# A Mamba/attention mixer and a mixture of 32 experts: the sums of the experts turned to tokens on partitions, the router fed without the norm, four down tiles

## The edit

- **Sums.** `add_up` takes `putT` as the stationary and `o_slot` as the moving operand: four matmuls over 512 columns in place of eight over 256. The four banks hold y with tokens on partitions. They start with `b_dn` (4 matmuls) and with x itself (16 matmuls of `xT` with the identity), both ahead of the first gather. The factor g_f is multiplied into `o_slot`, now made by VectorE (`gain_rows`), and into `b_dn`. At the end ScalarE copies the four banks out; VectorE's eight operations and the 16 transposes are gone.
- **Router.** The logits come from x: the router's weights are scaled beforehand (`w_scaled`), the shift's part (`base`) goes into `b_router`, and the reciprocal root of a token's mean square (`row_rstd`) multiplies the logits and the entries of `pick`. Scale and shift of h are applied in ScalarE's copy of the gathered columns, 8 operations for 2. `top_sum` gives way to a replacement of the four best.
- **Beforehand.** `ffn_rows`, after `dt`, makes what this needs: 16 + 2 + 2 + 8 matmuls on TensorE and some 12 operations on VectorE, after `dta`. `b_ada` is added to the rows.
- **Down weights.** Four tiles, two per parity of the expert; the fourth lies where `hT` and `wide` were. SP's order becomes down(n+1), gate/up(n+1).
- **Small loads.** `norm_ffn` is loaded twice on its own, `b_ada` as 12 rows, `b_dn` at the start; `b_gu` waits only for `wo3`.
- **Memory.** `qk_raw` lies in `sc`, `probT2` in `idx`, `cbs` in `early`; `h_tok` and the smaller tiles of the experts stand in another order.

```diff
@@ start, POOL
-    add_rows(0, "norm_ffn", chunk(a["norm_ffn_2"][0]), 8)
-    add_rows(1, "b_ada", a["b_ada_2"].rearrange("o (c p) -> (o c) p", p=P), 48)
...
-    N_BCAST = 12
+    N_BCAST = 15
...
         pool.dma_start(rel_bias[:, :], a["rel_bias_2"]).then_inc(ev("bcast_in"), 16)
+        pool.dma_start(b_ada[:, :], a["b_ada_2"].rearrange("o (g n) -> (o g) n", g=12)).then_inc(ev("bcast_in"), 16)
+        with nc.allow_non_contiguous_dma(reason="1024 numbers"):
+            pool.dma_start(norm_ffn[:, :], a["norm_ffn_2"][0].rearrange("(c p) -> p c", p=P))\
+                .then_inc(ev("bcast_in"), 16)
+        pool.dma_start(norm_ffn_rows[:, :], a["norm_ffn_2"][0].rearrange("(p k) -> p k", k=KC))\
+            .then_inc(ev("bcast_in"), 16)
         pool.dma_start(w_router[:, :, :], a["w_router_2"][0].rearrange("(k p) n -> p k n", p=P))\
             .then_inc(ev("bcast_in"), 16)
-        pool.wait_ge(ev("h_ready"), 4 * (DEPTH + 2))
         pool.dma_start(b_dn[:, :], a["b_dn_2"][0]).then_inc(ev("b_dn_in"), 16)
+        read_out(pool, "wo3")
@@ modulation, VectorE
-        ch.after(dve.tensor_copy(mod_rows[:, :], psum[:, BANKS, :]), ev("mod_rows"))
+        ch.after(dve.tensor_copy(mod_rows[:, :], psum[:, BANKS, :]))
+        tt(mod_rows[0:12, :], mod_rows[0:12, :], b_ada[:, :], ALU.add, ev("mod_rows"))
@@ ffn_rows, TensorE, between dt and g0
+            bank = take("rows")
+            for k in range(KC):
+                lhs = mod_rows[:, k:512:KC]
+                for half in range(2):
+                    mm = pe.matmul(bank[half * HEAD:half * HEAD + HEAD, 12 * k:12 * k + 12], lhs,
+                                   K["mod_sum"][:, :], start=True, stop=True)
+            full(mm, "rows")
+            bank = take("gains")
+            for half in range(2):
+                mm = pe.matmul(bank[half * HEAD:half * HEAD + HEAD, :],
+                               K["mod_sum"][:, 10 + half:11 + half].broadcast_to([P, HEAD]), mod_rows[:, :],
+                               start=True, stop=True)
+            full(mm, "gains")
+            for half in range(2):
+                bank = take(f"gain{half}")
+                mm = pe.matmul(bank[0:NE, :], K["mod_sum"][:, 10 + half:11 + half].broadcast_to([P, NE]),
+                               mod_rows[:, :], start=True, stop=True)
+                full(mm, f"gain{half}")
+            bank = take("base")
+            for k in range(KC):
+                mm = pe.matmul(bank[:, 0:NE], modT[:, 24 + k:25 + k].broadcast_to([P, P]), w_router[:, k, :],
+                               start=(k == 0), stop=(k == KC - 1))
+            full(mm, "base")
@@ router, TensorE, after the wo products
-        norm_sums("f.", None)
...
+        pe.wait_ge(ev("w_scaled"), 1)
+        for c in range(KC):
+            if c % 2 == 0:
+                read_out(pe, f"wo{c // 2}")
+            q = slice(32 * (c % 4), 32 * (c % 4) + 32)
+            mm = pe.matmul(psum[q, banks["router"][0], 0:T], w_scaled[:, c, :], xT[:, c, :],
+                           start=(c < 4), stop=(c >= 4), skip_group_check=True)
...
+            for b in range(NB):
...
+                mm = pe.transpose(psum[:, banks[name][0], c % 4 * P:c % 4 * P + P], xT[:, c, b * P:(b + 1) * P],
+                                  ident[:, :])
...
+            if c % 2:
+                pe.wait_ge(ev("sq_d"), 4 * norm_sums.n + c // 2 + 1)
+                for c1 in (c - 1, c):
+                    q = slice(32 * (c1 % 4), 32 * (c1 % 4) + 32)
+                    mm = pe.matmul(psum[q, banks["squares"][0], 0:T], ones[:, 0:32], wide[:, c1, :],
+                                   start=(c1 < 4), stop=(c1 >= 4), skip_group_check=True)
+        full(mm, "squares")
+        bank = take("token")
+        read_out(pe, "squares")
+        for b in range(NB):
+            pe.matmul(bank[:, NB * NE + b:NB * NE + b + 1], wide[:, 1, b * P:(b + 1) * P], mean_ne[:, :],
+                      start=True, stop=True)
+        read_out(pe, "router")
+        for b in range(NB):
+            mm = pe.matmul(bank[:, b * NE:(b + 1) * NE], wide[:, 0, b * P:(b + 1) * P], K["fold_ne"][:, :],
+                           start=True, stop=True)
+        full(mm, "token")
@@ sums, TensorE
+                    mm = pe.matmul(psum[:, 2 * b + half, :], putT[r, side, b * P:(b + 1) * P], o_slot[r, :],
+                                   start=False, stop=False, skip_group_check=True)
...
+        for b in range(NB):
+            for half in range(2):
+                bank = psum[:, 2 * b + half, :]
+                pe.matmul(bank, gateT[:, b * P:(b + 1) * P], b_dn[:, 512 * half:512 * half + 512],
+                          start=True, stop=False, skip_group_check=True)
+                for i in range(4):
+                    pe.matmul(bank[:, i * P:(i + 1) * P], xT[:, 4 * half + i, b * P:(b + 1) * P], ident[:, :],
+                              start=False, stop=False, skip_group_check=True)
         pe.wait_ge(ev("picked"), 1)
-        gather(2)
+        gather(2, 6)
@@ router and gather, ScalarE
+        rows_of_tokens(0, 0)
         act.wait_ge(ev("top"), 1)
         for b in range(NB):
             ins = act.activation(rt[:, 5, b, :], rt[:, 2, b, :], ACT.Exp, bias=rsm[:, 20 + b:21 + b])
...
+        rows_of_tokens(0, 1)
+        rows_of_tokens(1, 0)
+        rows_of_tokens(1, 1)
         read("gateT", gateT[:, :], cols=slice(0, T), rows=slice(0, NE))
...
+                for k in range(4 * part, 4 * part + 4):
+                    ins = act.activation(hg[:, k, 0:width, :], bank[:, k % 4, 0:width, :], ACT.Identity,
+                                         bias=shift_rows[:, k:k + 1], scale=scale_rows[:, k:k + 1])
@@ down tiles, SP
+        for j in range(2):
+            sp.wait_ge(*slot_last[NG - RING + j])
+            load_gate_up(0, j)
+        sp.wait_ge(ev("mixed"), 4)
+        load_down(0, 0, 0)
+        load_down(0, 0, 1)
+        for j in range(2, 4):
+            sp.wait_ge(*slot_last[NG - RING + j])
+            load_gate_up(0, j)
+        load_down(1, 1, 0)
+        read_out(sp, "ht11")
+        read_out(sp, "token")
+        load_down(1, 1, 1)
+        next_gate_up(1, 1)
+        with sp.Fori(1, PAIRS) as i:
+            next_down(2 * i - 1, 2 * i, 0)
+            next_gate_up(2 * i, 2 * i)
+            next_down(2 * i, 2 * i + 1, 1)
+            next_gate_up(2 * i + 1, 2 * i + 1)
@@ o_slot, VectorE; the end, ScalarE
+            dve.wait_ge(ev("down_done1"), n + 1)
+            dve.tensor_tensor(o_slot[:, :], psum[:, 7, :], gain_rows[:, :], ALU.mult).then_inc(ev("o_slot"), 1)
...
+        act.wait_ge(ev("added"), extra + NE)
         for b in range(NB):
             for j in range(2):
-                act.wait_ge(ev("turned_out"), 2 * b + j + 1)
-                act.activation(h_tok[:, b, 512 * j:512 * j + 512], psum[:, 4 + 2 * b + j, :], ACT.Copy)\
+                act.activation(h_tok[:, b, 512 * j:512 * j + 512], psum[:, 2 * b + j, :], ACT.Copy)\
                     .then_inc(ev("out_rows"), 1)
```

More of the change, by code:

```diff
@@ L220, in mixer_moe_kernel @@
     cumq = sb("cumq", [P, NB * HB], where=first)
+    b_ada = sb("b_ada", [12, 512], where=first)
     x_stats = sb("x_stats", [P, NB, 2, 6], where=first)
@@ L261, in mixer_moe_kernel @@
     third = ExitStack()
-    h_tok = sb("h_tok", [P, NB, D], where=third)
-    w_down = sb("w_down", [P, 2, 4 * D], where=third)
-    b_dn = sb("b_dn", [NE, D], where=third)
-    b_gu = sb("b_gu", [4 * NE, 512], where=third)
     hg = sb("hg", [P, KC, 2, CAP], where=third)
@@ L275, in mixer_moe_kernel @@
     rt = sb("rt", [P, 8, NB, NE], where=third)
+    w_down_3 = sb("w_down", [P, 3, 4 * D], where=third)
+    w_down = [[w_down_3[:, 0, :], w_down_3[:, 1, :]], [w_down_3[:, 2, :], spare[:, :]]]
+    h_tok = sb("h_tok", [P, NB, D], where=third)
     rsm = sb("rsm", [P, 32], where=third)
+    row_rstd = sb("row_rstd", [P, NB], where=third)
+    four = sb("four", [P, NB, 8], where=third)
     pos = sb("pos", [P, NB, 4, NE], where=third)
@@ L1056, in todo_list, with expert @@
                 mm.then_inc(ev("todo_sum"), 1)
-        def expert(n, side, before, first=False, gather_after=None):
+        def expert(n, side, pair, before, first=False, gather_after=None):
             bias(side)
@@ L1075, in expert @@
                 if j == 0:
-                    if not first:
+                    if first:
+                        pe.wait_ge(ev("hg"), 2)
+                    else:
                         pe.wait_ge(ev("o_slot"), n)
@@ L1484, in _, with rows_of_tokens @@
         read("o2.1", q2[:, 2:4, :])
-        norm("f.", [f"wo{j}" for j in range(4)], lambda c: mix_scale[:, 8 + c:9 + c], lambda c: modT[:, 24 + c:25 + c], hT, 1)
+        exp_table()
+        for j in range(4):
+            r = slice(2 * j, 2 * j + 2)
+            read_out(act, f"wo{j}")
+            act.activation(wide[:, r, :], xT[:, r, :], ACT.Square).then_inc(ev("sq_d"), 1)
+        read("squares", wide[:, 1, :], cols=slice(0, T))
```

(10 more changed lines are left out.)

209 lines of the change are left out of this document (111 added, 98 removed).

## The program it belongs to

```python
mod = silu(c) @ w_ada + b_ada                    # 6 x 1024 numbers
sh_m, sc_m, g_m, sh_f, sc_f, g_f = split(mod, 6)
...
x = x + g_m * (mixed @ w_out)
h = rms(x, norm_ffn) * (1 + sc_f) + sh_f         # x / sqrt(mean(x*x) + eps) * norm_ffn
logits = h @ w_router + b_router                 # [256, 32]
gates = softmax(top_4(logits))
for e in experts:                                # for the tokens that chose e
    g, u = split(h[tokens] @ w_gu[e] + b_gu[e], 2)
    act = (min(g, 7) * sigmoid(1.702 * min(g, 7))) * (clip(u, -7, 7) + 1)
    y[tokens] += gate * (act @ w_dn[e] + b_dn[e])
x = x + g_f * y
```

## Baseline

| what | us |
|---|---|
| median of 3 executions | 1702.54 |
| the three | 1699.69, 1702.54, 1702.94 |
| the profiled execution, its own time | 1703.73 |
| its span, first to last instruction | 1701.9 |
| TensorE busy in the span | 1580.8 |
| VectorE, ScalarE, POOL busy | 394.1, 298.8, 19.5 |

### Its profile

The page is one execution under the profiler, slowest core; times in us unless marked ns, Lnnn a source line. Parts: engine busy times, 40 slices in busy tenths (PEclk is TensorE's granted clock), DMA queues, the critical chain, the costliest instruction groups (busy, mean ns, idle before and its releaser), DMA issues.

```text
span 1701.9 us, 19443 instructions
## 1 busy us (share of the span) xinstructions
PE 1580.8 (93%) x7907; PEld 921.5 (54%) x7907; DVE 394.1 (23%) x889; ACT 298.8 (18%) x584; POOL 19.5 (1%) x40
## 2 busy tenths in 40 slices
PE   7989999998999999979999999989999998999995
PEld 6858787785887778853343434333333333343332
DVE  2442113412444381122111111111111111111101
ACT  1324104223222431021011101110100101011010
POOL 4000000000000000000000000000000000000000
PEclk9999999998999999979999999999999999999998
DMA  9764644546322424359999999999999999999994
GB/s 266 177 219 162 225 171 159 191 145 236 131 100 75 149 99 148 128 178 403 427 427 428 429 428 429 428 429 428 429 428 429 429 427 429 428 429 428 429 428 177
DMA packets 83752, 515.04 MB, mean 303 GB/s; under 512 B 4872, under 2 KB 8248, under 8 KB 59128
## 3 DMA queue, kind: packets, MB, share of 16 engines
q1 hardware_dynamic: 82488, 513.43, 74.9%
q0 software_dynamic: 1184, 0.92, 0.7%
q10 hardware_dynamic: 32, 0.01, 0.0%
HBM read 511.20 MB, written 3.15 MB: 302 GB/s over the span
## 4 chain that ended last, share of the span: by engine, by line
PE 73%; DMA 19%; DVE 4%; ACT 3%; issue 1%; SPq 0%; DVEq 0%; ACTq 0%
PE psum L450 25%; PE psum L1033 20%; DMA ring<-in_w_gu 16%; PE psum L1102 9%; PE psum L1006 4%; PE psum L459 3%; DMA ring<-in_w_in 2%; PE psum L1016 2%; PE psum L1024 1%; PE psum L509 1%; PE psum L490 1%; PE psum L595 1%; ACT hiddenT L1515 1%; ACT hg L1504 0%; PE psum L484 0%
## 5 line engine op out<-in xcount | busy, mean ns | idle before, releaser
L1033 PE MATMUL psum<-ring,hg 128*64 128x512 f32 x2048 | 458.7, 596 | 21.5 <-DMA ring<-in_w_gu 21.5
L450 PE MATMUL psum<-hT,ring 128*128 128x256 f32 x1504 | 337.1, 384 | 4.7 <-ACT hT L1298 4.3
L450 PEld LDWEIGHTS psum<-hT,ring 128*128 128x128 f32 x1504 | 287.5, 193 | 52.9 <-issue 13.0
L1033 PEld LDWEIGHTS psum<-ring,hg 128*64 128x64 f32 x2048 | 139.0, 137 | 312.7 <-issue 267.6
L1102 PE MATMUL psum<-w_down,hiddenT 128*64 128x512 f32 x1024 | 229.2, 600 | 28.2 <-ACT hiddenT L1515 25.2
L1102 PEld LDWEIGHTS psum<-w_down,hiddenT 128*64 128x64 f32 x1024 | 74.9, 138 | 162.1 <-issue 162.1
L1959 DVE TENSOR_SCALAR gu<-psum 128x512 f32<-128x512 f32 x32 | 22.1, 692 | 529.3 <-PE psum L1033 529.3
L1511 ACT ACTIVATE hidden<-gu 128x512 f32<-128x512 f32 x32 | 20.2, 630 | 316.4 <-DVE gu L1959 316.4
L1006 PE MATMUL psum<-pick,h_tok 128*128 128x128 f32 x512 | 63.3, 284 | 2.9 <-DVE passes L1942 2.9
L459 PE MATMUL psum<-ring,hT 128*128 128x260 f32 (+2 forms) x192 | 60.4, 470 | 6.0 <-DMA ring<-in_w_in 6.0
L1006 PEld LDWEIGHTS psum<-pick,h_tok 128*128 128x128 f32 x512 | 60.3, 197 | 8.1 <-issue 5.0
(11 more groups left out here) (381 smaller groups left out, 1170.9 us busy)
## 6 DMA issues: line engine op xcount, KB each, us to landing
ring<-in_w_gu SPq DMA_DIRECT2D x128, 2048.0 KB, 22.6
w_down<-in_w_dn SPq DMA_DIRECT2D x64, 2048.0 KB, 20.8
ring<-in_w_in SPq DMA_DIRECT2D x24, 2048.0 KB, 8.8
ring<-in_w_ada SPq DMA_DIRECT2D x12, 2048.0 KB, 9.3
ring<-in_w_out SPq DMA_DIRECT2D x6, 2048.0 KB, 7.9
ring<-in_w_in SPq DMA_DIRECT2D x2, 2064.0 KB, 16.4
ring<-in_w_ssm_o SPq DMA_DIRECT2D x2, 2048.0 KB, 8.4
ring<-in_w_in SPq DMA_DIRECT2D x1, 2112.0 KB, 12.2
```

What stands on the lines that cost most here:

```text
L450: mm = pe.matmul(bank[0:m, c * T:(c + 1) * T], w[:, k, c0 + c * P:c0 + c * P + m], src[:, k, :], start=(i == 0), stop=(i == k_n - 1))
L1033: mm = pe.matmul(psum[half * CAP:(half + 1) * CAP, 4 + part, :], hg[:, k, side, :], w[:, c0:c0 + 512], start=False, stop=(k == KC - 1), sk ...
```

## Measured

About level: a run takes 0.3% more time than it did.

The kernel after takes 1705.61 us (median of 20 executions, 1702.82 to 1709.49), the one before 1700.76 in the same series (20, 1698.91 to 1702.94): a ratio of 1.003, 95% interval 1.0023 to 1.0036. It is slower by 4.9 us, where I forecast no change.

The account below looks back on a forecast made before the run. Experts were taken as bound by DMA bytes, ending a fixed distance after expert 0's first slot release. Terms 7.2 + 0.4 + 7.1 - 7.3 + 0 - 7.3 = +0.1 gave 1702.5 us, no change; range 1692 to 1710.

Parts of the forecast that it names:

- part 4: From the mixer through router and gather to expert 0's first released ring slot: earlier choice outweighs added products, -7.3 us.
- rival 3: Clock stays at half through `b_dn`, x and the gather: 8.9 us beyond the sum, 1711.4 us; chance 0.13.
- Part 3: The added products of `ffn_rows` on TensorE between `dt` and `g0`: +7.1 us.
- Part 1: The start: the small `norm_ffn` load, priced like `d_skip`, and `b_dn` hold up the weights' queue, +7.2 us.
- Rival 1: At the start, the small `norm_ffn` load is cheap: 7 us fall away, 1695.5 us; chance 0.20.
- Part 2: The modulation: adding `b_ada` to 12 rows ahead of the products, for one operation less, +0.4 us.
- Part 5: The experts' down tiles: two more tiles and SP's new order gain nothing, 0 us, bounds -9.8 and 0.
- the lookahead: Rival on the down tiles: 4.2 MB loaded before the first slot's release count, 1692.7 us; chance 0.07.
- Part 6: The tail: VectorE operations and transposes gone, TensorE's loop of empty passes becomes its last act, -7.3 us.

Follow-up runs that it names:

- no_x: The kernel after without the 16 products that put x into the sums, so the output lacks the residual; 1698.68 us (1 execution).
- no_b_dn: The kernel after without the four products of `b_dn` ahead of the gather, so the output lacks the down bias; 1698.52 us (1 execution).
- rows_late: The kernel after with the products of `ffn_rows` moved behind `g0` and `g1`; 1707.71 us, ratio to before 1.003.
- late_ffn: The kernel after with `b_ada`, both `norm_ffn` loads, `w_router` and `b_dn` issued only once the 2 MB bias write has landed; 1706.09 us, ratio to before 1.0027.
- down_late: The kernel after with SP's old order again, down tiles behind gate/up tiles and none loaded ahead; 1706.29 us, ratio to before 1.0029.
- before_again: The kernel before, unchanged, run for a second profile; 1702.38 us (1 execution).
- late_sums: The kernel after with the products of `b_dn` and x moved behind expert 1's gate/up products; 1703.06 us, ratio to before 1.0006.
- guard_tail: The kernel after with one condition (any overfull expert?) around TensorE's loop of 15 empty passes; 1701.8 us, ratio to before 0.9995.
- spread: The kernel after with `b_dn` and x added one bank at a time in experts 22, 24, 26 and 28; 1702.51 us, ratio to before 1.0011.

## Review

### Why the forecast was wrong

The step that failed is part 4, by rival 3 (given 0.13). I let the products of `b_dn` and x take 6.9 us and added 1.8 for the clock. Measured are 15.9 us for them and 5.5 for the gather in place of 3.8: 8.9 us more, which is the price that I had put on rival 3. I took the 1.8 from the gather of before, which the gap cost 2.0 us. There the level returned within products of 128 rows; I had not asked whether products of 32 rows do the same. The change put just these ahead of the gather, and in no_x they didn't bring the level back, while in no_b_dn those of 128 rows did. The Trainium skill (TensorE: Matmul & The Clock Gate, What's actually happening) says that "the default state is throttled, and activity releases the throttle"; by that rule the 16 us of unbroken work would have released it. The trace does not agree: the granted clock stayed at 0.50 through all 16. Of the rest of part 4, the router's part took 0.7 and the way to `gateT` 0.6 more than I had. -7.3 forecast, +2.9 measured.

Part 3: 9.4 for 7.1 (7.8 to 9.4 in the fifteen profiles with the products in this place). In rows_late the same products take 6.6 at full clock, so the working by pieces was good; the miss is the clock, which my sum had only in part 4.

Part 1: 7.2 forecast, about 0 measured: S is 161.7 in the median of the 12 runs with these loads at the start, and 162.6 and 161.1 in the two profiles of before. Rival 1 was right in this, the load of `norm_ffn` is cheap. It landed 15.2 us after issue, but in the slow stretch that `d_skip` makes anyway: 8 us at 45 GB/s after, 8 us at 50 before. In late_ffn, without `d_skip` near it, it landed in 4.2. I had priced it by count, size and destination, which are `d_skip`'s, and these don't set the price. The size of what `d_skip`'s stretch costs was right: taking it out gave some 8 us.

Part 2 came as worked out (ScalarE's table load at 403.73, 0.4 beyond the start's shift). Part 5 held: 908.1 for 907.3, and down_late shows that the lookahead is worth nothing; the eight copies of `hg` stay within this 0.8. Part 6 held: -7.1 for -7.3, TensorE's loop is the last act.

Together: +0.1 forecast, +10.2 (part 4), +2.3 (part 3), -7.2 (part 1), +0.8 (part 5), +0.2 (part 6), and about -2.0 for the stage up to `dt`, which I had unchanged: +4.4, against 4.9 measured. That stage is shorter where its granted clock is higher (before_again); whether the change or chance sets that clock was not tried, so this term is an average and not a cause.

Two errors of 7 to 10 us stood against each other. That the forecast came within 3.1 us is luck.

### What to carry to other kernels

Before work is put ahead of a release that sets the pace of a long stage, ask what clock it will run at there: here TensorE was busy and the level stayed at 0.50 all the same. Better, put it where that stage has slack, and not ahead of another release. The price of a small load can't be read from its count and size; look in the windows for what the queue moves while it is under way. Moving a slow one pays only if its stretch doesn't land in front of the next awaited tile. An empty loop at the end of one engine's program is part of the time.

### What the runs showed that I had not expected

The granted clock was 0.50 for 24 us (741 to 765) with TensorE busy for the last 20 of them, and 1.00 during the same products at 797 us in late_sums. It also fell to 0.50 at 461 us with no gap at all, behind products of 16 and 12 columns, and in rows_late behind those of 16 columns alone; in before it stayed at 1.00 behind the same ones.

Fifteen passes that do nothing on TensorE cost 4.2 us of the end by guard_tail, and 6 us more in spread, whose only difference there is longer code ahead of the loop; why longer code costs that was not tried.

The two DMAs of `d_skip`, 1024 single numbers together, hold the queue of the weights to 48 GB/s for 8 us; `norm_ffn`, 1024 single numbers too, leaves it at 204. What differs is that `d_skip` comes as two DMAs, each of which reads its 8 numbers again for every one of 64 partitions, and `norm_ffn` as one that reads 1024 different numbers. Which of it counts was not tried. The Trainium skill (DMA: Bandwidth & Descriptors, Why small descriptors are slow (HBM only)) puts a fixed cost on each packet; no run here shows that cost by itself.
